# Dilated heads' bias tables: the first pair's made between the last column tiles of the odd projection, the second pair's in a home of their own

### What does this kernel compute?

```python
DIL_CONFIGS = ((128, 1), (512, 4), (2048, 16))

def odd_mixer(h, w_in, w_out):
    ...
    cq, ck, cv, sq, sk, sv = split_cols(h @ w_in, ODD_SPLITS)
    ...
    slopes = alibi_slopes(DIL_GROUPS * DIL_HEADS_PER_GROUP).reshape(DIL_GROUPS, DIL_HEADS_PER_GROUP)
    o_dil = dilated_attention(groups(cq), groups(ck), groups(cv), slopes)
    o_sb = stick_breaking_attention(heads_first(sq, SB_HEADS), heads_first(sk, SB_HEADS),
                                    heads_first(sv, SB_HEADS))
    return jnp.concatenate([heads_last(o_dil), heads_last(o_sb)], axis=-1) @ w_out

# in dilated_attention, for each block of 128 queries and each group g:
            s = (jnp.einsum('bhqd,bhqnd->bhqn', qblk[:, g], kg).astype(jnp.float32) * scale
                 - slopes[g][:, None, None] * steps_f[None, None, :])
            ...
            m = jnp.max(s, axis=-1, keepdims=True)
            e = jnp.exp(s - m)
            den = jnp.sum(e, axis=-1, keepdims=True)
```

### Which lines change?

The table becomes two: the first pair's stays where it was, the second pair's lies in hT, in blocks 2 to 6, of which the odd mixer's output uses only blocks 0 and 1 while the dilated units run. Each of the six instructions of a table is now a part of its own, followed by a wait until it is done. The first pair's parts are issued two at a time after the copies of tiles 29, 30 and 31, the last of the projection. The second pair's are issued two at a time ahead of the scores of units 1, 2 and 3 (counted from 0).

```diff
         s3 = a.take(2, 2, DIL_W)
-        bias3 = Area().take(2, DIL_W)
+        bias3 = [Area().take(2, DIL_W),
+                 hT[:, 2:7, :].rearrange("p k n -> p (k n)").rearrange("p (r w) -> p r w", r=2)]
...
-                                   bias3[:, hd % 2, b0:b0 + w]) for hd in heads], w))
+                                   bias3[p][:, hd % 2, b0:b0 + w]) for hd in heads], w))
...
             dve.wait_ge(*wide_step("odpre", "kept"))
+            dsl = slopes(3 * DIL_H)
+
+            def dil_part(pair, n):
+                r, g = divmod(n, 3)
+                w = 2 * P if g == 0 else S
+                at = DIL_AT[g]
+                link(dve.scalar_tensor_tensor(bias3[pair][:, r, at:at + w], rel[:, S - w:S], dsl[g * DIL_H + 2 * pair + r],
+                                              cst(f"dil{g}")[:, S - w:S], ALU.mult, ALU.add))
+
             for i, (o, m, w) in enumerate(odin_out):
...
+                if i >= SB_VALUES_AT[-1] + 1:
+                    for n in (2 * (i - SB_VALUES_AT[-1] - 1), 2 * (i - SB_VALUES_AT[-1] - 1) + 1):
+                        dil_part(0, n)
             dve.wait_ge(sem("odin_copied"), len(odin_out))
-            dsl = slopes(3 * DIL_H)
 
             def dil_bias(u):
-                if u % TT == 0:
-                    for r in range(2):
-                        for g in range(3):
-                            w = 2 * P if g == 0 else S
-                            at = DIL_AT[g]
-                            b = dve.scalar_tensor_tensor(bias3[:, r, at:at + w], rel[:, S - w:S], dsl[g * DIL_H + 2 * (u // TT) + r],
-                                                         cst(f"dil{g}")[:, S - w:S], ALU.mult, ALU.add)
-                    link(b)
+                if u in (1, 2, 3):
+                    for n in (2 * (u - 1), 2 * (u - 1) + 1):
+                        dil_part(1, n)
```

### Where does the old version spend its time?

The page is one execution under the profiler, slowest core; times in us unless marked ns, Lnnn a source line. Parts: engine busy times, 40 slices in busy tenths (PEclk is TensorE's granted clock), DMA queues, the critical chain, the costliest instruction groups (busy, mean ns, idle before and its releaser), DMA issues.

```text
span 2046.2 us, 23382 instructions
## 1 busy us (share of the span) xinstructions
PE 1978.6 (97%) x9687; PEld 1307.9 (64%) x9687; DVE 906.1 (44%) x1371; ACT 700.7 (34%) x1168; POOL 13.9 (1%) x28
## 2 busy tenths in 40 slices
PE   6999999999999899998999999999998899999999
PEld 4754543333333267765588887877786568888787
DVE  4364132211211145463276665336456447666433
ACT  4354211111111141573343333235443544333323
POOL 1000000000000000000000000000000000000000
PEclk8999999999999999999999999999998999999999
DMA  9359269999999951401133332222121014333221
GB/s 326 132 208 287 92 258 428 427 428 427 428 427 428 427 155 37 139 1 34 49 103 98 88 103 85 101 87 77 63 83 42 1 47 118 102 83 103 91 74 42
DMA packets 167164, 344.39 MB, mean 168 GB/s; under 512 B 19755, under 2 KB 142235, under 8 KB 151571
## 3 DMA queue, kind: packets, MB, share of 16 engines
q1 hardware_dynamic: 165907, 340.91, 45.8%
q0 software_dynamic: 944, 1.91, 0.4%
q10 hardware_dynamic: 208, 0.07, 0.0%
HBM read 340.76 MB, written 2.11 MB: 168 GB/s over the span
## 4 chain that ended last, share of the span: by engine, by line
PE 88%; DMA 6%; DVE 4%; ACT 2%; issue 1%; ACTq 0%; DVEq 0%; SPq 0%
PE bank L1993 21%; PE bank L1240 13%; PE bank L2010 12%; PE bank L1808 10%; PE bank L1827 4%; PE bank L1718 3%; PE bank L788 3%; PE bank L1192 2%; PE bank L832 2%; PE bank L809 2%; DMA norm_area<-in_w_down 2%; DMA ring<-in_w_up 2%; DMA const<-in_w_up 2%; PE bank L1180 2%; PE bank L1777 1%; PE bank L1592 1%
## 5 line engine op out<-in xcount | busy, mean ns | idle before, releaser
L533 DVE TENSOR_TENSOR ring_low<-ring,w_high 128x2048 fp32r<-128x2048 f32 (+1 forms) x87 | 198.4, 2282 | 119.5 <-ACT w_high L526 119.4
L1993 PE MATMUL bank<-h_high,ring_low 128*128 128x512 f32 x640 | 249.7, 390 | 0.0
L526 ACT ACTIVATE w_high<-ring 128x2048 fp32r<-128x2048 f32 (+1 forms) x87 | 165.3, 1903 | 242.0 <-PE bank L1993 174.0
L1993 PE MATMUL bank<-low_ff,w_high 128*128 128x512 f32 x608 | 238.3, 392 | 0.0
L1993 PE MATMUL bank<-h_high,w_high 128*128 128x512 f32 x608 | 236.5, 389 | 0.0
L2010 PE MATMUL bank<-ff_split,w_high 128*128 128x512 f32 x704 | 221.9, 395 | 1.6 <-DVE work L2646 1.6
L2010 PEld LDWEIGHTS bank<-ff_split,w_high 128*128 128x128 f32 x704 | 131.7, 187 | 36.5 <-DVE work L2646 2.4
L2010 PE MATMUL bank<-ff_split,ring_low 128*128 128x512 f32 x352 | 138.7, 394 | 0.0
L1993 PEld LDWEIGHTS bank<-h_high,ring_low 128*128 128x128 f32 x640 | 120.3, 188 | 26.5
L1993 PEld LDWEIGHTS bank<-h_high,w_high 128*128 128x128 f32 x608 | 114.1, 188 | 25.2
L1993 PEld LDWEIGHTS bank<-low_ff,w_high 128*128 128x128 f32 x608 | 114.1, 188 | 24.5
(11 more groups left out here) (391 smaller groups left out, 3288.1 us busy)
## 6 DMA issues: line engine op xcount, KB each, us to landing
ring<-in_ffn_w_up SPq DMA_DIRECT2D x88, 512.0 KB, 5.1
ring<-in_w_up SPq DMA_DIRECT2D x16, 2048.0 KB, 23.8
ring<-in_w_down SPq DMA_DIRECT2D x12, 2048.0 KB, 27.2
ring<-in_ffn_w_down SPq DMA_DIRECT2D x22, 1024.0 KB, 4.9
ring<-in_w_ada SPq DMA_DIRECT2D x18, 1024.0 KB, 7.0
moe_high<-in_w_gate SPq DMA_DIRECT2D x8, 2048.0 KB, 23.2
const<-in_w_up SPq DMA_DIRECT2D x8, 2048.0 KB, 23.1
work<-in_w_gate SPq DMA_DIRECT2D x8, 2048.0 KB, 23.5
```

The costliest lines, as they stand in the source:

```text
L526: act.activation(high_of(n, words), slab_view(g)[:, 0:words], ACT.Copy).then_inc(sem("split_high"), 1)
L533: dve.tensor_tensor(ring_low[:, slot_of(g), 0:words], slab_view(g)[:, 0:words], high_of(n, words).bitcast(F32), ALU.subtract).then_inc(sem ...
L1993: mm = pe.matmul(bank[n % 6][:, :], st[k], mv[k], start=(k == 0), stop=(k == len(st) - 1))
```

### How long did it take before?

| what | value |
|---|---|
| median of 3 runs | 2049.39 us (2049.31 to 2054.24) |
| profiled execution, its own time | 2048.03 us |
| profiled execution, span of the trace | 2046.2 us |
| PE (TensorE) busy | 1978.6 us, 97% of the span |
| DVE (VectorE) busy | 906.1 us, 44% |
| ACT (ScalarE) busy | 700.7 us, 34% |
| chain that ended last | PE 88%, DMA 6%, DVE 4%, ACT 2%, issue 1% |

### Faster or slower?

Run time stayed within half a per cent, down by 0.16%.

The changed kernel takes 2046.88 us (median of 17 runs, 2045.24 to 2051.26), against 2049.47 us for the kernel before in the same comparison (17 runs, 2047.36 to 2054.24). That is 2.6 us less; the ratio is 0.9984, with a 95% interval of 0.9978 to 0.9991. The profiled execution has a span of 2044.2 us.

A forecast was written before the change was run, and what follows sets the result against it. The prediction took VectorE to set the pace around the change. Its terms, -1.8 us for the first pair, +0.5 for the second and -1.0 for the clock, summed to -2.3 us: 2047.1 us, range 2044.8 to 2050.0.

The forecast's parts named there:

- The first pair: After the last column tile's copy: 3.2 us leave the path, two parts costing about 1.4 us stay; gain 1.8 us.
- The second pair: Ahead of units two to five: VectorE pays about 3.3 us, gets 2.8 us back at the fifth; loss about 0.5 us.
- The clock at the fifth unit: Ahead of unit five: VectorE and TensorE come nearly together, the clock's second fall vanishes; estimated 1 us off the path.
- The first low stretch: After the last column tile: the clock's first fall probably only moves to unit two, where new parts make TensorE wait; no size.
- The way to the other side: Units two to four: shorter waits keep the clock at 0.50, costing about 8 us, ending near 2056 us; chance of slower 0.04.

### Why was the prediction right, and which of its steps missed?

The prediction was 2047.1 us, 2.3 us less than before, within 0.3%; measured were 2046.88 us, 2.6 us less. The main cause of the gain is that the first pair's bias table left the path behind the last column tile. With that part of the change alone the kernel took 2046.93 us, against 2049.30 for the kernel before, and with the second part alone 2048.88, which these runs cannot tell from no difference. That the sum came so close is partly luck: its second term was mis-sized, and the reason that it gave for the third was only half right.

**The first pair: 1.8 us forecast, 1.9 us measured.** The step said that four of six instructions fit between the copies of the last tiles, and that two, of about 1.4 us, stay behind the last copy. In the trace the two take 1.41 us, and VectorE reads the first scores 1.84 us after the start of the last copy, where it was 3.72. One reading was wrong and did no harm: the 2.3 us taken for the distance of two copies are VectorE's idle time between them; the copies start 2.83 us apart. How far this can be carried is shown by a kernel that puts all six instructions ahead of the last copy: it took 2045.30 us, but only 0.69 of the 1.41 us were won at the first reading, since VectorE then waits 0.66 us for TensorE's scores.

**The second pair: a loss of 0.5 us forecast; measured, a gain of 0.16 us when it is moved alone.** This term was mis-sized. The step said that the work is only carried to where VectorE is the bound too. That is so: with this part alone the kernel is 2.8 us behind at the fourth unit and level at the fifth. But the six instructions filled two of VectorE's idle gaps, not only the 0.39 us ahead of the fourth unit: the 0.46 us inside the third unit went too, as TensorE's scores were there in time behind the later reading. And 3.0 us came back at the fifth unit, not 2.8. The cost was also added up a little high: 1.1 + 1.1 + 1.4 - 0.39 is 3.2 us and not 3.3. Behind the first part the forecast's sign was right: by the fifth unit the changed kernel's two profiles stand 0.1 and 0.9 us behind the one with the first part alone (24.90 and 25.64 us after the last copy, against 24.77).

**The clock at the fifth unit: 1 us forecast, 1.1 us measured, for a reason that was only half right.** The step said that the low clock there vanishes when VectorE and TensorE come nearly together, so that TensorE's long wait ends. In both profiles of the changed kernel the granted clock is 1.00 there, the higher of its two levels (2.4 GHz), and from the first reading of the fifth unit's scores to that of the sixth it takes 8.3 us in place of 9.4. Six products of TensorE put into that wait in the kernel before, with no bias moved, brought this to 7.6 us and the kernel to 2047.21 us: the clock does lie on the path. But with the second pair moved alone the wait shrank as well, from 3.44 to 0.44 us, and the clock still fell in two profiles of two, 3.6 us later and for half as long, with nothing won. TensorE's waits just ahead of that fall, 0.44, 0.20 and 0.82 us, are the same in the changed kernel, where the clock stayed up; so these three alone do not decide it. In all three profiles of kernels with both parts moved there was no fall here. What makes the difference is not settled by these runs.

**The first low stretch: forecast to move to the second unit.** It did not begin there. In the two profiles of the changed kernel it began 3.7 and 2.8 us after the last copy, where the first unit's scores are read, and in the kernel before after 3.0 us. What was not foreseen is how loosely it is tied to the waits. It was still there with the first pair moved alone, where TensorE's first wait was only 1.13 us, and it was about 7 us long in one profile of the changed kernel and 14 us in the other.

**The way to the other side.** It was that the clock stays low through units two to four, at about 8 us. The second profile of the changed kernel came near to that, with a mean clock of 0.53 over 13 us. It stood only 0.7 us behind the first profile at the fourth unit, as VectorE sets the pace there. So a price of 8 us was far too high.

The Trainium skill, TensorE: Matmul & The Clock Gate, Part 1, has it that the half clock is the default which activity lifts, and that one and the same kernel meets the change of clock after a different number of matmuls from run to run. The traces agree with the second of these: the changed kernel's low stretch behind the last copy lasted about 7 us in one profile and 14 us in the other, with the same instructions.

What stays open: the two parts were timed to gain 2.4 and 0.4 us alone and 2.6 us together. Whether the second part adds anything to the first lies within the intervals. The profiles put it at 0.4 and 0.8 us (70.64 us for the stretch with the first part alone, 70.25 and 69.82 with both), but the larger figure comes from the profile in which the low clock at the last unit is missing; up to the sixth unit's scores that profile is only 0.1 us ahead (33.96 against 34.04 us).

### What carries over to other kernels?

Work whose inputs are ready early belongs in the engine's idle time ahead of the last event that the next stage waits for; count what is left behind that event, and expect no gain beyond the point where the next stage waits for another engine instead, here after 0.69 of 1.41 us. Moving work within a stretch that the same engine bounds returns little more than the gaps that it fills: moved alone, the second pair's 3.2 us of work gained 0.16 us. Where one engine makes TensorE wait and its clock falls, look first at whether the slow matmuls that follow lie on the path: at the fifth unit they did, for 1.1 to 1.9 us, and at the first units a low stretch twice as long cost 0.7 us.

### What did the runs show of the hardware?

- The clock fell without a long wait of TensorE just ahead. With the second pair moved alone the last waits before the fall were 0.44, 0.20 and 0.82 us, and the next twelve transposes ran mostly at the lower level (mean clock 0.55 and 0.52 in the two profiles), in 3.01 and 3.02 us. The changed kernel has the same three waits in the same place, and its clock stayed at 1.00.
- The same instructions met a different clock in two executions of the changed kernel: the low stretch after the last copy was about 7 and 14 us long, and the one at the last unit was there once and missing once. A single profile therefore shows one of several courses; the difference for this stretch was 70.25 against 69.82 us.
- The mean granted clock of a kernel's runs does not tell its gain. It rose from 0.9889 to 0.9907 with the second pair moved alone, which was 0.4 us faster (ratio 0.9993, 0.9984 to 1.0001), and to 0.9898 with the first pair moved alone, which was 2.4 us faster (0.9983, 0.9975 to 0.9992).
- Six products of no use, put into a wait of TensorE, made the kernel 2.1 us faster (ratio 0.9987, 0.9978 to 0.9996); its profile shows 1.85 us less from the fifth unit's scores to the sixth's, where the matmuls behind the products ran at the higher level.
